# A hybrid encoder layer on eight cores: the gates' sigmoids move from VectorE to ScalarE, and loads, a weight copy and an order of groups are rearranged

### What is the reference?

```python
u = rms_norm(x, norm_g)
aq, ak, av, ag, bq, bk, bv, bg, gm = split(u @ w_in)      # 10752 columns in all
# branch A: 8 heads, two softmax maps each (64 features), values of 128 features
s = aq_m @ ak_m.T / 8 - slope_h * abs(i - j)              # m = 0, 1
w = softmax(s_0) - lam * softmax(s_1)
oa = rms_norm(w @ av, a_subln_g) * 0.2 * silu(ag)
# branch B: 8 query heads of 128 features, 2 key-value heads
bq, bk = axial_rope(rms_norm(bq)), axial_rope(rms_norm(bk))
ob = (softmax(bq @ bk.T / sqrt(128)) @ bv) * silu(bg)
ga, gb = split(sigmoid(gm))
h = x + (ga * (oa @ w_proj_a) + gb * (ob @ w_proj_b)) @ w_out
out = rms_norm(h, final_g)
```

### What does the change do?

Five edits. (1) `silu_exp` on ACT makes the sigmoid itself, as exp(-ln(1 + exp(-g))), with two more instructions in place on EM; DVE's add and reciprocal go, and `silu_end` only multiplies. (2) In a row PE takes the sums after the filling work, no longer before it, and `place_banks` plays it in that order. (3) The copy of w_out is cut into 16 DMAs of 1 MB read and 512 KB written, each issued behind one of the ring's loads 4 to 19. (4) In stage 0 POOL holds loads back: the weights of branch B's values until x block 0 is scaled, the ring's first two until block 2, the second half of branch A's value weights until block 5, the constants until block 10; and SP loads NG ahead of x block 1. (5) In `fill_order` group 2 of `qB` of head h moves from the head before to the start of head h, and groups 3, 0 and 1 each move one place later.

```diff
         prev = [("pv", 8 * (h - 1) + j) if h else None for j in (6, 7)]
         pv = [("pv", 8 * h + j) for j in range(6)]
-        out.append([("q", h, 3), prev[0], (k, n, 0), prev[1], ("g", h, 0), (k, n, 1), pv[0], (k, n, 2), pv[1],
+        row = [("q", h, 3), prev[0], (k, n, 0), prev[1], ("g", h, 0), (k, n, 1), pv[0], (k, n, 2), pv[1],
                     ("g", h, 1), pv[2], (k, n, 3), pv[3], (q, n, 0), ("g", h, 2), pv[4], (q, n, 1), pv[5],
-                    (q, n, 2), ("g", h, 3)])
+                    (q, n, 2), ("g", h, 3)]
+        out.append([x for x in row if x != ("qB", 0, 2)])
     for h in range(8):
         J = 64 + 8 * h
-        row = [("qB", h, 3), ("pv", J - 2), ("gB", h, 0), ("pv", J - 1), ("qB", h + 1, 0), ("pv", J), ("gB", h, 1),
-               ("pv", J + 1), ("qB", h + 1, 1), ("pv", J + 2), ("gB", h, 2), ("pv", J + 3), ("qB", h + 1, 2),
+        row = [("qB", h, 2), ("pv", J - 2), ("gB", h, 0), ("pv", J - 1), ("qB", h, 3), ("pv", J), ("gB", h, 1),
+               ("pv", J + 1), ("qB", h + 1, 0), ("pv", J + 2), ("gB", h, 2), ("pv", J + 3), ("qB", h + 1, 1),
                ("pv", J + 4), ("gB", h, 3), ("pv", J + 5)]
+        if h == 0:
+            row[3], row[4] = row[4], row[3]
...
-            for kind, x in AUX[i]:
-                sums(kind, x)
             for x, part in PARTS[i]:
                 if x[0] == "pv":
                     weights_by_values(x[1], part)
                 else:
                     project(x, part)
+            for kind, x in AUX[i]:
+                sums(kind, x)
...
-            eng.activation(out=EM, in_=PS[BANK[x]][:, :], func=AF.Exp, scale=-1.0).then_inc(*up("em", x))
+            eng.activation(out=EM, in_=PS[BANK[x]][:, :], func=AF.Exp, scale=-1.0).then_inc(*up("em", (x, 0)))
+            act.wait_ge(*of("em", (x, 0)))
+            eng.activation(out=EM, in_=EM, func=AF.Ln, bias=1.0).then_inc(*up("em", (x, 1)))
+            act.wait_ge(*of("em", (x, 1)))
+            eng.activation(out=EM, in_=EM, func=AF.Exp, scale=-1.0).then_inc(*up("em", x))
...
             dve.wait_ge(*of("em", x))
-            eng.tensor_scalar(out=EM, in0=EM, scalar1=1.0, scalar2=None, op0=ALU.add).then_inc(*up("e1", x))
-            dve.wait_ge(*of("e1", x))
-            eng.reciprocal(out=EM, in_=EM).then_inc(*up("e1", (x, 1)))
-            dve.wait_ge(*of("e1", (x, 1)))
             eng.tensor_tensor(out=SG[x[2]], in0=PS[BANK[x]][:, :], in1=EM, op=ALU.mult).then_inc(*up("sg", x))
...
-        pool.wait_ge(*of("sm", "prod"))
+        pool.wait_ge(*of("xb", 0))
         eng.dma_start(out=TMP[:, 0:8192].bitcast(BF16), in_=wvb_d[:, :]).then_inc(*up("dvb", 0, 16))
+        pool.wait_ge(*of("xb", 2))
         ring(0)
         ring(1)
+        pool.wait_ge(*of("xb", 5))
         for half in range(2):
             eng.dma_start(out=WV[1][half], in_=wv_d[1][:, half * 4096:(half + 1) * 4096].rearrange(
                 "p (k c) -> p k c", k=8)).then_inc(*up("dv1", half, 16))
+        pool.wait_ge(*of("xb", 10))
         eng.dma_start(out=CID, in_=cid_d[:, :]).then_inc(*up("dcid", 0, 16))
...
-        for ob in range(4):
-            eng.dma_start(out=wob_d[ob], in_=wout_d[ob]).then_inc(*up("dwc", ob, 16))
         for i in range(4, len(WORDER)):
             ring(i)
+            if i < 20:
+                ob, c_ = (i - 4) // 4, slice((i - 4) % 4 * 2048, ((i - 4) % 4 + 1) * 2048)
+                eng.dma_start(out=wob_d[ob][:, c_], in_=wout_d[ob][:, c_]).then_inc(*up("dwc", ob if i % 4 == 3 else (ob, i), 16))
...
-        for nb in range(2):
-            eng.dma_start(out=xs[nb], in_=x_d[nb * 128:(nb + 1) * 128, :]).then_inc(*up("dx%d" % nb, nb, 16))
+        eng.dma_start(out=xs[0], in_=x_d[0:128, :]).then_inc(*up("dx0", 0, 16))
         eng.dma_start(out=NG, in_=ng_d[:, :]).then_inc(*up("dng", 0, 16))
+        eng.dma_start(out=xs[1], in_=x_d[128:256, :]).then_inc(*up("dx1", 1, 16))
```

More of the change, by code:

```diff
@@ L35 @@
         "nm", "ve", "ex", "em", "sq", "ln", "rs", "gt", "fn",
-        "sm", "xb", "vd", "kv", "ns", "wn", "e1", "sg", "oc", "qd", "ep", "kp", "rp", "sw", "ro", "mm", "mg", "ad", "rd",
+        "sm", "xb", "vd", "kv", "ns", "wn", "sg", "oc", "qd", "ep", "kp", "rp", "sw", "ro", "mm", "mg", "ad", "rd",
         "dc0", "dc1", "dng", "drope", "dcid", "dv0", "dv1", "dvb", "daug", "dk1", "dwx", "dwc", "dfg", "dlast",
@@ L169, in place_banks @@
     for i in range(NR):
+        for x, p in PARTS[i]:
+            if x[0] != "pv" and p == 0:
+                take(x, DONE_ROW[x] + (3.0 if x[0][0] == "g" else 2.0))
         for kind, x in AUX[i]:
@@ L173, in place_banks @@
                 take(("w", x), i + 3.2)
-        for x, p in PARTS[i]:
-            if x[0] != "pv" and p == 0:
-                take(x, DONE_ROW[x] + (3.0 if x[0][0] == "g" else 2.0))
     return bank, before, last
```

### What does the profiler show before the change?

How to read it: one execution, slowest core, us unless ns; L and a number is a source line. 1 busy time by engine, 2 the same in 40 slices (tenths; PEclk the granted TensorE clock), 3 DMA queues, 4 the chain that set the end, 5 groups by cost and what they waited for, 6 DMA issues and landing times.

```text
span 2840.4 us, 35775 instructions; the slowest of 8 cores (2811.8 to 2840.4 us)
## 1 busy us (share of the span) xinstructions
PE 2354.5 (83%) x11728; PEld 1162.4 (41%) x11728; DVE 1459.3 (51%) x2269; ACT 1165.7 (41%) x2268; POOL 81.7 (3%) x158
## 2 busy tenths in 40 slices
PE   1995487878878787767777888869999999999998
PEld 0552244444444444333333444434444444444443
DVE  1322377777777777776766788852122221122243
ACT  1421366666666666654544566640111111111222
POOL 0000000000000000000000000000000000000000
PEclk9997699989999999987999999987899999999999
DMA  9847754444545454337654688865345344444374
GB/s 191 205 99 82 107 92 84 83 79 86 83 83 94 75 89 77 73 59 110 118 99 87 126 139 143 140 119 95 67 68 88 68 82 75 75 81 120 128 221 147
DMA packets 596259, 293.71 MB, mean 103 GB/s; under 512 B 569328, under 2 KB 569712, under 8 KB 588528
## 3 DMA queue, kind: packets, MB, share of 16 engines
q1 hardware_dynamic: 574544, 203.73, 35.1%
q0 software_dynamic: 21536, 87.70, 19.7%
HBM read 219.68 MB, written 25.17 MB: 86 GB/s over the span
## 4 chain that ended last, share of the span: by engine, by line
PE 52%; DVE 24%; issue 12%; ACT 3%; DMA 3%; another core or an unknown queue 3%; SPq 1%; DVEq 1%; ACTq 0%
PE psB L494 8%; PE psA L494 8%; PE psB L374 8%; DVE tmp L796 7%; PE psB L384 4%; PE psB L512 4%; PE psA L512 4%; PE psA L553 4%; PE psB L553 4%; PE psA L434 3%; PE psB L396 3%; DVE p L747 3%; ACT p L600 2%; DVE p L749 2%
## 5 line engine op out<-in xcount | busy, mean ns | idle before, releaser
L600 ACT ACTIVATE p<-psA 128x1024 bf16<-128x1024 f32 x768 | 783.2, 1021 | 611.1 <-PE psA L434 230.3
L374 PE MATMUL psB<-u,wr 128*128 128x512 bf16 x2624 | 718.6, 405 | 2.7 <-ACT tmp L624 1.4
L434 PE MATMUL psA<-kx,qx 96*128 96x512 bf16 (+7 forms) x1216 | 340.3, 370 | 81.7 <-ACT p L600 81.5
L374 PEld LDWEIGHTS psB<-u,wr 128*128 128x128 bf16 x2624 | 265.6, 103 | 309.1 <-issue 69.7
L494 PE MATMUL psB<-u,wr 128*128 128x512 bf16 x1024 | 235.0, 389 | 5.3 <-DVE p L798 5.3
L494 PE MATMUL psA<-u,wr 128*128 128x512 bf16 x1024 | 232.4, 386 | 0.0
L796 DVE RECIPROCAL tmp<-tmp 128x512 f32<-128x512 f32 x64 | 214.6, 3353 | 6.6
L396 PE MATMUL psB<-wt,vb 128*128 128x256 bf16 x1024 | 138.7, 290 | 90.2 <-DVE kx L789 43.1
L434 PEld LDWEIGHTS psA<-kx,qx 96*128 96x128 bf16 (+1 forms) x1216 | 125.1, 104 | 214.5 <-issue 124.8
L464 PE MATMUL psB<-tmp,cid 128*128 128x256 bf16 x64 | 19.2, 299 | 181.0 <-DVE tmp L772 178.2
L751 DVE TENSOR_TENSOR p<-p 128x2048 bf16<-128x2048 bf16 x128 | 156.9, 1226 | 13.3
(11 more groups left out here) (180 smaller groups left out, 2610.1 us busy)
## 6 DMA issues: line engine op xcount, KB each, us to landing
wr<-w_in POOLq DMA_DIRECT2D x105, 512.0 KB, 5.2
wt<-x SPq DMA_DIRECT2D x16, 1024.0 KB, 6.7
wr<-w_proj POOLq DMA_DIRECT2D x32, 512.0 KB, 5.1
u<-x SPq DMA_DIRECT2D x10, 1024.0 KB, 6.7
out<-u SPq DMA_DIRECT2D x9, 1024.0 KB, 8.8
w_out_bf<-w_out POOLq DMA_DIRECT2D x4, 2048.0 KB, 52.9
wt<-p SPq DMA_TRANSPOSE x256, 4.3
vr<-w_out_bf SPq DMA_DIRECT2D x2, 2048.0 KB, 25.3
```

The source lines that it names most:

```text
L374: r = eng.matmul(PS[BANK[x]][:, :], lhsT=w[:, kc, :], rhs=u_tokens(kc, x[2] * BS, BS), start=(kc == 0), stop=(kc == KC - 1))
L434: return eng.matmul(ps[:, c0:c1], lhsT=QX[m][0:hi, q0:q0 + 128], rhs=KX[h % 2][m][0:hi, k0 + c0:k0 + c1], **flags)
L600: eng.activation(out=dst[:, half * 1024:(half + 1) * 1024], in_=pair(i), func=AF.Exp, scale=float(scale), accum_out=asum(T, m, half)).then ...
```

### What were the times without the change?

| | |
|---|---|
| runs | 2852.51, 2987.38 and 3043.43 us, median 2987.38 |
| profiled execution, its own time | 2841.91 us |
| its span (core 7, the slowest; the cores lie between 2811.8 and 2840.4) | 2840.4 us |
| busy share of the span: PE, DVE, ACT | 83%, 51%, 41% |
| mean granted clock of TensorE, core 7 | 0.930 |
| DMA, mean over the span | 103 GB/s |

### What was expected?

PE was taken to wait mostly for DVE's squares (178.2 us), and A's start to stall on the w_out copy; -12 - 45 - 123 - 14 - 28 - 75 = -297 against 2841.9 gave 2545 us, range 2450 to 2700.

### Faster or slower?

The kernel now needs 7.9% less time.

The changed kernel takes 0.921 of the time before [0.9142, 0.9278]: a median of 2680.18 us in four runs (2615.43 to 2871.04; a fifth took 2628.13) against 2919.95 (2846.45 to 3043.43). The comparison leaves out runs in which the cores of a die were disturbed, so the ratio isn't that of the two medians. The profiled execution took 2629.29 us; before it was 2841.91. Of these 213 us some 20 have nothing to do with the change. In the gates' stage, which it doesn't touch, core 7, the slowest before, took 687.9 us, with the clock of 0.81 in the earlier trace rows, and core 6 took 690.7; the other six cores before, and all eight after, took 666 to 668.

A forecast was written before the change was run, and what follows sets the result against it.

The forecast's parts named there:

- compute part: Sigmoid, sums and group order in branches A and B: -123 for six heads, -14, -28 and -75 us.
- DMA part: Stage 0's held-back loads, -12 us, and the copy of w_out cut into pieces, net -45 us.
- (b): Copy of w_out in branch A: pieces cost full time in late transposes, 75 + 27 instead of 33, 2614 us; chance 0.09.
- Start: Stage 0: loads held back, first product near 42 us, -12 us; bounds 33 saved to 10 lost.
- The copy's payback: Branch A: pieces of w_out make transposes late, 33 us paid back; bounds 0 and 75.
- The stall at the start of A: First transposes and an exponential of A wait behind the w_out copy; cutting it saves 75 + 3 us.
- A's heads: Branch A's heads: reciprocal off DVE and later sums shorten waits, 119.5 to 99 us each, -123 for six.
- The new waits of PE for exponentials: Branch A: ACT's added passes make PE wait at L434, 1.1 us per gate group, some 30 us.
- Last head of A and branch B: Less DVE work: last head 148 to 120 us, -28; branch B -75, bounds -30 and -110.
- The order of groups: `fill_order` in branch B: the new order by itself gains nothing, except that it relieves the last head of A.
- (a): Branches A and B: another engine takes the waits over, A's heads fall only to 110, 2670 us; chance 0.17.
- (d): Branch A to the end: denser work is granted clock 0.81, +490, 3035 us, slower; chance 0.03.

The follow-up runs named there:

- e8: Changed kernel, second half of value weights loaded at once, w_out pieces moved away from heads' ends: median 2525.10 us, ratio 0.8931 to the kernel before.
- e10: Kernel before with only the copy of w_out cut into pieces: median 2826.40 us, ratio 0.9976.
- e6: e1 with ten w_out pieces behind stage 0's last transpose and six singly at row 37: median 2531.42 us, ratio 0.8957 to the kernel before.
- e4: Changed kernel with add and reciprocal on DVE again, one pass on ACT: median 2788.69 us, ratio 0.9858 to the kernel before.
- e3: Changed kernel with the sums ahead of the row's filling work again: median 2668.90 us, ratio 0.9433 to the kernel before.
- e5: Changed kernel with the old order of groups in `fill_order`: ratio 0.9287 to the kernel before.
- e9: e8 with the old order of groups too: median 2527.84 us, ratio 0.8944 to the kernel before.
- e2: Changed kernel with only the second half of branch A's value weights issued early, other holds kept: ratio 0.9227 to the kernel before.
- e1: Changed kernel with stage 0's loads issued as in the kernel before: mean span 2593.3 us, 12 us under the changed kernel; no ratio.
- e7: Changed kernel with the second half of value weights, still at block 5, in 16 DMAs with smaller rows: ratio 0.926 to the kernel before.

### Why was the prediction right in the compute part and wrong in the DMA part?

2545 us was forecast for an execution like the profiled one, which took 2629. That lies inside the range, but above the 2470 to 2620 that the forecast gave itself, and nearest to the 2614 of rival (b). The sum also had some luck: 20 us came from the clock of core 7 in the gates' stage, for which nothing was forecast, and without them the miss of 84 us would be 104. The step that says what the engines do held; two steps about DMA didn't.

**Start: wrong, in sign.** The prediction took -12 and said that holding the second value weights back might cost 10 us at most, by PE waiting for these weights. A began 28 us later, 40 off the forecast and outside that bound, and not by PE lacking weights: all its long waits in this stage are for transposes. The prediction had the held-back loads run beside blocks 3 to 8 and put a price only on weights that come late. What it left out is the price of the transposes there: `xb` releases a load and the transpose of a block at once, and the transposes crawl. Two parts of the step held: block 0 is scaled at 27.6 (29 forecast), and PE starts before 62.08. But the first product came at 54.71 instead of 42, with the weights of branch B's values released together with the first transpose; no run moves this hold alone. `e8`, which in stage 0 keeps the other holds and drops only that of the second half, begins A at 227, 4 us under the 231 before, so these holds are worth a third of what was forecast.

**The copy's payback: right mechanism, size wrong.** The stall at the start of A went (head 0: -83.5 for -84, in part by luck: the pieces alone brought 64.4 in `e10` where -78 + 8 = -70 was forecast, and the rest of the change 19 where 14 was). The prediction charged 33 us for the pieces, 25 of them to heads 1 to 4, with "a transpose that meets the pair is late by about 9 us instead of 4" and 5 us at each head's end. Transposes there took up to 27.2 us, heads 1 to 4 cost 14.6 us more than head 6 each and head 5 8.3: 4 x 14.6 + 8.3 = 67 us, against those 25; that is near the upper bound of 75 that the prediction kept, and near what the stall cost as one. So heads 1 to 4 took more than 110 us on the mean, which the prediction had named as a sign of being wrong, by the pieces and not by the compute part. `e6` gets 68 of it back, and `e10` shows the payback on the kernel before. The stall also isn't where the prediction would have looked for it: `pv` waits for transposes only 5.8 us in all. It is the exponential of the tile three further on, which writes the buffer being transposed, that is late, as it was in the earlier trace rows. Part of the price is the clock: 0.65 in the stretch of the stall and 0.54 in the 7 us behind it, where ACT and PE already work again.

**A's heads: right.** Head 6, which meets no copy, takes 98.0 us on the mean (99 forecast). The reciprocal is what stood ahead of the square: `e4` brings 12.1 of the 21 us back, `e3` 8.5, together nearly all of it. Four waits of 1.2 us per head were forecast, and 29 of 1.27 are left in all. ACT's two passes cost what a row of before gave for its like:

```profile
L614 ACT ACTIVATE tmp<-tmp 128x512 f32<-128x512 f32 x64 | 40.4, 631 | 6.1 <-ACT tmp L612 0.4
L612 ACT ACTIVATE tmp<-tmp 128x512 f32<-128x512 f32 x64 | 40.3, 630 | 6.2 <-ACT tmp L610 0.4
```

These rows are of the list of groups by line (busy us, mean ns, idle before). The handover of 0.1 us is in the idle: 6.1 us over 64. The new waits of PE for exponentials are about 60 us where no pieces disturb (`e8`), twice the 30 forecast; which of them stand behind sigmoids wasn't taken apart.

**Last head of A and branch B: right but for small sizes.** -24.7 for -28, and -68.5 for -75 in B. Steady heads reach 63.3 instead of 60 to 61, at a clock of 0.97 and a DMA share of 0.90. Head 7 gains 13.6, 7 more than forecast, and the heads with extra groups 12.1 instead of 15. The order of groups is worth nothing, as was said (`e5`, `e9`).

**Rivals.** (a), another engine takes over, would have had 110 us in head 6; it has 98.0, so (a) falls, although heads 1 to 4 at 112.6 look like it. (b), the pieces cost their full time, said 2614 by 102 us for them. Its mechanism is what happened, at 67 in heads 1 to 5; its sum comes near the measured one by luck too, as it holds nothing for the late start. (d) did not occur in the profiled execution: no core has 0.81 in it, and the 5.6 us gained in the gates' stage are the stretch of the earlier trace rows that two cores of before had at 0.81. That it can occur in A is seen in `e2`, where cores 0 and 1 have 0.81 for over 500 us between 55 and 597 us; that the change has a part in it is not shown.

**Left open.** Why heads 0 to 4 take longer with the pieces when A begins earlier (12 us of 26 in `e1`, 16 of 16 in `e7`, 5 of 31 on cores 4 to 7 of `e2`) was not settled. That the pieces are at fault is shown by `e6` and `e8`, which keep the early start; how they fall differently wasn't taken apart. One thing differs besides: the eight cores begin A within 6 us of each other in `e1` and 5 in `e7`, but 22 in the changed kernel. Whether their loads then disturb one another is not shown by any run.

### What carries over to other kernels?

A load that is held back should not be released by the semaphore that also starts a transpose: here that made two transposes crawl and A begin 28 us late, and issuing this one load at once ended it. (A release that falls between two transposes was not tried.) Cutting a big copy into pieces gains next to nothing where each piece is sent together with another load just ahead of a transpose that the next tiles wait for; the same pieces, sent singly in the middle of a head or while PE still has work of the stage before, were worth 68 us. And look at a stage that meets no copy (here head 6) to judge the compute part of a change by itself.

### What did the runs show of the hardware?

That a transpose slows beside a load was to be seen in the earlier trace rows; how much was not expected. The DMA engines have packets under way throughout (a share of 1.29 from 110 to 120 us), but only 71 GB/s come of it, little over a third of the 192 of the first 84 us of before. A transpose of 4.3 us takes 46.5 beside loads in 288 large packets, 9.0 beside the same bytes in 2304 small ones.

The Trainium skill (DMA: Bandwidth & Descriptors, Queues, rings and completion order) says that a DMA engine takes turns between the queues that have work, one packet at a time. The trace agrees in so far as the size of POOL's packets matters: with packets an eighth as large SP's queue moved 8.27 MB instead of 2.47 in the same 52 us. It doesn't show that such turns are the whole cause. SP's queue had 2730 packets in that time and POOL's 288, some nine for each large one, so, if these are packets in that sense, not every small one waited for a large one; and from the shares above a packet of SP took 0.23 us on the mean and one of POOL 1.18 (in `e7` 0.05 and 0.11, the latter for an eighth of the bytes).
